# Weights and norm vectors handed over in other layouts, and the last weight roundings at another place

## The edit

All weights come in pieces whose float32 rows are 2 KB and contiguous, so each row is written as 1 KB of bf16. Before, the gate and up units were written in rows of 512 B (256 columns), the windowed-query weights `Wqb` by eight transfers in rows of 128 B (64 columns), the windowed K and V weights `Wkvb` in rows of 512 B; these now have 1 KB rows, and `Wqb` is one transfer. Units and weights whose rows had 1 KB keep them, with a contiguous source. The two norm vectors `norm_mix` and `norm_ffn` come as 128 x 8 and are read by partitions instead of element by element. The rounding of units 30 to 41 moves from Y and W of tile 0 to the first twelve gate-and-up jobs of tile 0. Units wait in seven groups of six, not in four groups of 8, 10, 12 and 12.

```diff
@@ -540,15 +540,12 @@
 
     x = din("x", [SEQ, D])
     meta = din("meta_tokens", [NMETA, D])
-    w_in = din("w_in", [D, PROJ_W])
-    w_ba = din("w_branch_a", [512, D])
-    w_bb = din("w_branch_b", [512, D])
-    w_out = din("w_out", [D, D])
-    w_g = din("w_ff_gate", [D, DFF])
-    w_u = din("w_ff_up", [D, DFF])
-    w_d = din("w_ff_down", [DFF, D])
-    n_mix = din("norm_mix", [D])
-    n_ffn = din("norm_ffn", [D])
+    w_k, w_v, w_q, w_qb = [din(n, [8, 128, 512]) for n in ("w_k", "w_v", "w_q", "w_qb")]
+    w_kvb = din("w_kvb", [4, 128, 512])
+    w_units = din("w_units", [UNITS, 4, 128, 512])
+    w_gates = din("w_gates", [4, 8, 128, 512])
+    n_mix = din("norm_mix", [128, 8])
+    n_ffn = din("norm_ffn", [128, 8])
     n_fin = din("norm_final", [D])
     lam_in = [din(n, [64]) for n in ("lambda_q1", "lambda_k1", "lambda_q2", "lambda_k2")]
     subln_d = din("subln_gain", [128])
@@ -670,7 +667,7 @@
     v_ss, p_ss, p_rs2, p_rsf = sem("v_ss"), sem("p_ss"), sem("p_rs2"), sem("p_rsf")
     d_wk, d_wkvb, d_wv, d_wq, d_wqb, d_wg = sem("d_wk"), sem("d_wkvb"), sem("d_wv"), sem("d_wq"), sem("d_wqb"), sem("d_wg")
     t_first, a_first, v_first = sem("t_first"), sem("a_first"), sem("v_first")
-    d_kst, d_vst, d_qst, d_scr = sem("d_kst"), sem("d_vst"), [sem("d_qst0"), sem("d_qst1")], [sem(f"d_scr{i}") for i in range(4)]
+    d_kst, d_vst, d_qst, d_scr = sem("d_kst"), sem("d_vst"), [sem("d_qst0"), sem("d_qst1")], [sem(f"d_scr{i}") for i in range(7)]
     d_tab, d_q, d_kv = sem("d_tab"), [sem("d_q0"), sem("d_q1")], [sem("d_kv0"), sem("d_kv1")]
     t_s, v_b, a_p, t_pv, v_g = sem("t_s"), sem("v_b"), sem("a_p"), sem("t_pv"), sem("v_g")
     v_y = sem("v_y")
@@ -729,9 +726,7 @@
 
     def scr_group(u):
 
-        return 0 if u < 8 else 1 if u < 18 else 2 if u < 30 else 3
-
-    SCR_ALL = (8, 10, 12, 12)
+        return u // 6
 
     def units_done(st):
 
@@ -777,7 +772,7 @@
                 elif kind == "Q":
                     pe.wait_ge(d_wq, 16)
                 elif kind == "QB":
-                    pe.wait_ge(d_wqb, 128)
+                    pe.wait_ge(d_wqb, 16)
             if jb["j"] >= 6:
                 back = jobs1[jb["j"] - 6]
                 if back["on"] == "a":
@@ -1294,50 +1289,26 @@
         po.memset(vst[:, :, :, 128:129], 1.0).then_inc(p_ones, 1)
         po.memset(Vmeta[:, :, 128:129], 1.0).then_inc(p_ones, 1)
         po.memset(Vb[:, :, :, 64:65], 1.0).then_inc(p_ones, 1)
-        po.dma_start(out=Wk[:], in_=w_in[:, 512:1024].rearrange("(c p) n -> p c n", p=128)).then_inc(d_wk, 16)
+        po.dma_start(out=Wk[:], in_=w_k.rearrange("c p n -> p c n")).then_inc(d_wk, 16)
         def load_weights(k):
 
             if k == 0:
-                po.dma_start(out=Wkvb[:], in_=w_in[:, 2048:2304].rearrange("(c p) n -> p c n", p=128)).then_inc(d_wkvb, 16)
+                po.dma_start(out=Wkvb[:].rearrange("p (a b) n -> p a (b n)", b=2), in_=w_kvb.rearrange("c p n -> p c n")).then_inc(d_wkvb, 16)
             elif k == 1:
-                po.dma_start(out=Wv[:], in_=w_in[:, 1024:1536].rearrange("(c p) n -> p c n", p=128)).then_inc(d_wv, 16)
+                po.dma_start(out=Wv[:], in_=w_v.rearrange("c p n -> p c n")).then_inc(d_wv, 16)
             elif k == 2:
-                po.dma_start(out=Wq[:], in_=w_in[:, 0:512].rearrange("(c p) n -> p c n", p=128)).then_inc(d_wq, 16)
+                po.dma_start(out=Wq[:], in_=w_q.rearrange("c p n -> p c n")).then_inc(d_wq, 16)
             else:
-                for g in range(2):
-                    for r in range(4):
-                        po.dma_start(out=Wqb[:, :, r * 128 + g * 64:r * 128 + (g + 1) * 64],
-                                     in_=w_in[:, 1536 + (g * 4 + r) * 64:1536 + (g * 4 + r + 1) * 64].rearrange("(c p) d -> p c d", p=128)
-                                     ).then_inc(d_wqb, 16)
+                po.dma_start(out=Wqb[:], in_=w_qb.rearrange("c p n -> p c n")).then_inc(d_wqb, 16)
 
         def load_wg(j):
-            po.dma_start(out=Wg[:, :, j * 512:(j + 1) * 512],
-                         in_=w_in[:, 2304 + j * 512:2304 + (j + 1) * 512].rearrange("(c p) n -> p c n", p=128)).then_inc(d_wg, 16)
+            po.dma_start(out=Wg[:, :, j * 512:(j + 1) * 512], in_=w_gates[j].rearrange("c p n -> p c n")).then_inc(d_wg, 16)
 
         def cast_unit(u):
 
-            if u < 4:
-                wsrc = (w_ba, w_bb)[u % 2]
-                po.dma_start(out=w_scr[u].rearrange("p (c n) -> p c n", n=512),
-                             in_=wsrc[:, (u // 2) * 512:(u // 2 + 1) * 512].rearrange("(c p) n -> p c n", p=128)
-                             ).then_inc(d_scr[scr_group(u)], 16)
-            elif u < 8:
-                half, part = (u - 4) // 2, u % 2
-                po.dma_start(out=w_scr[u].rearrange("p (c n) -> p c n", n=512),
-                             in_=w_out[part * 512:(part + 1) * 512, half * 512:(half + 1) * 512].rearrange("(c p) n -> p c n", p=128)
-                             ).then_inc(d_scr[scr_group(u)], 16)
-            elif u < 30:
-                pair, sel = (u - 8) // 2, u % 2
-                wsrc = (w_g, w_u)[sel]
-                po.dma_start(out=w_scr[u].rearrange("p (c n) -> p c n", n=256),
-                             in_=wsrc[:, pair * 256:(pair + 1) * 256].rearrange("(c p) n -> p c n", p=128)
-                             ).then_inc(d_scr[scr_group(u)], 16)
-            else:
-                half, kk = (u - 30) // 6, (u - 30) % 6
-                nf = 4 if kk < 5 else 2
-                po.dma_start(out=w_scr[u, :, 0:nf * 512].rearrange("p (c n) -> p c n", n=512),
-                             in_=w_d[kk * 512:kk * 512 + nf * 128, half * 512:(half + 1) * 512].rearrange("(c p) n -> p c n", p=128)
-                             ).then_inc(d_scr[scr_group(u)], 16)
+            n = 2 if u in (35, 41) else 4
+            po.dma_start(out=w_scr[u][:, 0:n * 512].rearrange("p (c n) -> p c n", n=512),
+                         in_=w_units[u][0:n].rearrange("c p n -> p c n")).then_inc(d_scr[u // 6], 16)
 
         po.wait_ge(p_half, 1)
         for kb in range(33):
@@ -1418,12 +1389,11 @@
                 T, blk = st[1:]
                 po.wait_ge(a_sqf, T * 4 + blk + 1)
                 root(stt[:, 4 + blk, 2:3], stt[:, 4 + blk, 0:1], EPS).then_inc(p_rsf, 1)
-            elif k == "W" and st[1] == 0 and st[3:] == (1, 1):
-                cast_unit(38 + st[2])
+            elif k == "gu" and st[1] == 0 and st[3:] == (0, 1) and st[2] < 12:
+                po.wait_ge(t_job, ring[st[:4]]["j"] + 1)
+                cast_unit(30 + st[2])
             elif k == "Y" and st[3] == 1:
                 T, f = st[1:3]
-                if T == 0:
-                    cast_unit(30 + f)
                 slot, use = gate_slot(T, f)
                 po.wait_ge(v_free, freed(st))
                 po.tensor_tensor(out=mT[:, f, :], in0=sgG[slot][:, 0, :], in1=sgG[slot][:, 1, :], op=ALU.add).then_inc(p_m, 1)
@@ -1438,13 +1408,13 @@
         load_block(1)
         sp.dma_start(out=ident[:], in_=ident_d).then_inc(d_id, 16)
         load_block(2)
-        sp.dma_start(out=gmix[:], in_=n_mix.rearrange("(c p) -> p c", p=128), allow_slow_non_contiguous=True).then_inc(d_id, 16)
+        sp.dma_start(out=gmix[:], in_=n_mix).then_inc(d_id, 16)
         load_block(3)
         load_block(4)
 
         def load_consts():
             sp.dma_start(out=cst[:], in_=cst_d).then_inc(d_const, 16)
-            sp.dma_start(out=gffn[:], in_=n_ffn.rearrange("(c p) -> p c", p=128), allow_slow_non_contiguous=True).then_inc(d_const, 16)
+            sp.dma_start(out=gffn[:], in_=n_ffn).then_inc(d_const, 16)
             sp.dma_start(out=gfin[:], in_=n_fin.partition_broadcast(128)).then_inc(d_const, 16)
             sp.dma_start(out=subln[:], in_=subln_d.partition_broadcast(128)).then_inc(d_const, 16)
             sp.dma_start(out=esink[:], in_=sink_d.partition_broadcast(128)).then_inc(d_const, 16)
@@ -1487,7 +1457,7 @@
             w = u % UNITS
             n = 1024 if w in (35, 41) else 2048
             if u < UNITS:
-                sp.wait_ge(d_scr[scr_group(u)], 16 * SCR_ALL[scr_group(u)])
+                sp.wait_ge(d_scr[scr_group(u)], 16 * 6)
             sp.dma_start(out=Wr[u % NW][:, 0:n], in_=w_scr[w][:, 0:n]).then_inc(d_w[u % NW], 16)
 
         def load_gates(T, f):
@@ -1568,16 +1538,51 @@
     return nc
 
 
+def by_rows(w):
+
+    w = w.reshape(w.shape[0] // 128, 128, w.shape[1]).transpose(1, 0, 2).reshape(128, -1)
+    return np.ascontiguousarray(w.reshape(128, -1, 512).transpose(1, 0, 2))
+
+
+def unit_layout(w_in, w_ba, w_bb, w_out, w_g, w_u, w_d):
+
+    units = [None] * UNITS
+    for q in range(2):
+        for br in range(2):
+            units[2 * q + br] = by_rows((w_ba, w_bb)[br][:, q * 512:(q + 1) * 512])
+    at = 4
+    for half in range(2):
+        for part in range(2):
+            units[at] = by_rows(w_out[part * 512:(part + 1) * 512, half * 512:(half + 1) * 512])
+            at += 1
+    for pair in range(11):
```

(25 more changed lines are left out.)

## The computation

```python
proj = rms_norm(h, norm_mix) @ w_in            # 1024 x 4352: qa ka va qb kb vb ga gb
y_a = differential_attention(qa, ka, va, ...)  # 4 heads, 16 meta tokens + 4096 keys
y_b = windowed_gqa(qb, kb, vb, sink)           # 8 heads, 2 kv heads, window 128
merged = sigmoid(ga) * (y_a @ w_branch_a) + sigmoid(gb) * (y_b @ w_branch_b)
h = h + merged @ w_out
z = rms_norm(h, norm_ffn)
h = h + (silu(z @ w_ff_gate) * (z @ w_ff_up)) @ w_ff_down   # d_ff = 2816
return rms_norm(h, norm_final)[:, N_META:]
```

## Baseline

| | before |
|---|---|
| median of 3 runs | 2664.8 us (2662.19 to 2674.5) |
| the profiled execution: time, span | 2692.48 us, 2690.7 us (core 4) |
| spans of the 8 cores | 2654.5 to 2690.7 us, granted clock 0.975 to 0.988 |
| PE busy | 2521.5 us, 94% |
| ACT, DVE, POOL busy | 51%, 39%, 16% |
| chain that ended last | PE 82%, DMA 8%, DVE 3% |
| DMA queue of GpSimd | 59744 packets, 85.39 MB, 16.5% of 16 engines |
| DMA queue of SyncE | 104304 packets, 308.48 MB, 35.3% |

### Its profile

How to read it: one execution, slowest core, us unless ns; L and a number is a source line. 1 busy time by engine, 2 the same in 40 slices (tenths; PEclk the granted TensorE clock), 3 DMA queues, 4 the chain that set the end, 5 groups by cost and what they waited for, 6 DMA issues and landing times.

```text
span 2690.7 us, 50653 instructions; the slowest of 8 cores (2654.5 to 2690.7 us)
## 1 busy us (share of the span) xinstructions
PE 2521.5 (94%) x17296; PEld 1220.5 (45%) x17296; DVE 1049.5 (39%) x1899; ACT 1365.9 (51%) x2334; POOL 440.7 (16%) x596
## 2 busy tenths in 40 slices
PE   5999989899799999999999999999999999999898
PEld 2444434344344444444444444444444444444333
DVE  3333201012343454345444543453444354435532
ACT  2222246465366556656565666556655655655211
POOL 3011012012210221122112211221131122102200
PEclk9889989999899999999999999999999999999999
DMA  9966387955883363346234532543264336322542
GB/s 187 188 133 142 85 215 165 184 144 195 191 162 99 142 212 116 97 146 228 99 99 160 198 115 83 198 173 108 82 221 147 110 101 244 123 93 79 212 131 96
DMA packets 164290, 397.10 MB, mean 148 GB/s; under 512 B 23936, under 2 KB 72832, under 8 KB 159952
## 3 DMA queue, kind: packets, MB, share of 16 engines
q1 hardware_dynamic: 104304, 308.48, 35.3%
q0 software_dynamic: 59744, 85.39, 16.5%
HBM read 357.09 MB, written 88.64 MB: 166 GB/s over the span
## 4 chain that ended last, share of the span: by engine, by line
PE 82%; DMA 8%; DVE 3%; issue 2%; ACT 2%; POOL 1%; SPq 1%; DVEq 0%; ACTq 0%; POOLq 0%
PE psf L958 23%; PE psf L973 12%; PE psf L881 12%; PE psf L855 8%; PE psf L913 5%; DMA g_scr<-gst 5%; PE psf L937 4%; PE psf L925 4%; PE psf L816 2%; PE psf L789 2%; PE psf L801 2%; PE psf L813 2%; PE psf L862 2%; PE psf L865 1%; PE psf L887 1%
## 5 line engine op out<-in xcount | busy, mean ns | idle before, releaser
L1038 ACT ACTIVATE Pt<-psf,cst 128x512 bf16<-128x512 f32 x1160 | 733.8, 684 | 354.8 <-PE psf L855 351.8
L958 PE MATMUL psf<-mT,Wr 128*128 128x512 bf16 x2816 | 702.3, 381 | 8.2 <-DVE tg L1267 3.9
L1041 ACT ACTIVATE Pt<-psf 128x512 bf16<-128x512 f32 (+1 forms) x572 | 322.4, 591 | 362.3 <-DVE psf L1155 218.8
L881 PE MATMUL psf<-kvv,Pt 128*128 128x129 bf16 x5664 | 442.1, 222 | 22.8 <-DVE ybb L1198 7.3
L881 PEld LDWEIGHTS psf<-kvv,Pt 128*128 128x128 bf16 x5664 | 368.1, 98 | 187.7 <-issue 68.2
L958 PEld LDWEIGHTS psf<-mT,Wr 128*128 128x128 bf16 x2816 | 239.3, 98 | 300.0 <-issue 96.5
L973 PE MATMUL psf<-Wr,hidT 128*128 128x512 bf16 x1408 | 352.9, 380 | 0.5 <-issue 0.2
L855 PE MATMUL psf<-qt,kvk 64*128 64x512 bf16 x1416 | 277.1, 387 | 26.1 <-ACT Pt L1041 13.3
L913 PE MATMUL psf<-Zt,Wg 128*128 128x512 bf16 x1024 | 257.9, 388 | 21.6 <-ACT gst L1050 21.6
L1267 DVE SCALAR_TENSOR_TENSOR tg<-tg,psf 128x512 f32<-128x512 f32 x176 | 120.7, 686 | 308.0 <-ACT tg L1068 308.0
L1155 DVE SCALAR_TENSOR_TENSOR psf<-wtab,psf 128x512 f32<-128x512 f32 x256 | 165.0, 690 | 114.1 <-PE psf L855 113.7
(11 more groups left out here) (116 smaller groups left out, 2119.1 us busy)
## 6 DMA issues: line engine op xcount, KB each, us to landing
Wr<-w_scr SPq DMA_DIRECT2D x320, 512.0 KB, 4.2
g_scr<-gst SPq DMA_DIRECT2D x128, 256.0 KB, 5.0
sgG<-g_scr SPq DMA_DIRECT2D x64, 512.0 KB, 12.3
kvv<-v_scr POOLq DMA_DIRECT2D x16, 1032.0 KB, 8.3
xt<-x SPq DMA_DIRECT2D x32, 512.0 KB, 7.2
kvk<-k_scr POOLq DMA_DIRECT2D x16, 1024.0 KB, 5.3
h<-x SPq DMA_DIRECT2D x32, 512.0 KB, 5.6
out<-h SPq DMA_DIRECT2D x32, 512.0 KB, 3.2
```

What stands on the lines that cost most here:

```text
L881: ins = pe.matmul(PS3[:, ob, oo:oo + 129], lhsT=Pt[n % 2][:rows, s, qb * 128:(qb + 1) * 128], rhs=va, start=(it["first"] and ri % 3 == 0), ...
L958: ins = pe.matmul(bank(rbank(name)), lhsT=w[:, c * 256 + f % 2 * 128:c * 256 + (f % 2 + 1) * 128], rhs=mT[:, c, :], start=(c == 0), stop=( ...
L1038: act.activation(out=Pt[n % 2][:, half, :], in_=PS3[:, sbank(n, half), :], func=AF.Exp, scale=0.125, bias=cst[:, col:col + 1]).then_inc(a_ ...
L1041: act.activation(out=Pt[n % 2][:rows, half, :], in_=PS3[:rows, sbank(n, half), :], func=AF.Exp, scale=0.125).then_inc(a_p, 1)
```

## On the chip

The kernel now needs 0.66% less time.

| | before | after |
|---|---|---|
| median of 6 runs | 2663.5 us | 2651.0 us |
| ratio | | 0.9934, 95% interval 0.9909 to 0.9960 |
| profiled execution: time, span | 2692.48, 2690.7 us | 2652.23, 2650.5 us |
| spans of the 8 cores | 2654.5 to 2690.7 us | 2633.5 to 2650.5 us |
| packets of GpSimd's queue | 59744 | 40688 |

The kernel is 0.66% faster (0.4 to 0.9%), about 17.6 us of 2663.5 by the ratio (10.7 to 24.2); the medians of the table differ by 12.5 us. The forecast was 2636 us, about 28 us less than before; the time lies inside the range, and the gain is about six tenths of the forecast one.

What follows compares the result with a forecast made beforehand. The prediction took the kernel as bound by TensorE, busy 94% of the span, with only its waits to win: 9 + 4.6 + 12 + 6 = 31.6 us, less 3 us, giving 2636 us, range 2616 to 2657 us.

Steps and rivals of the forecast that it cites:

- Step 1: Kernel start: norm vector stored by partitions lands near 6 us, 9 us less; windowed-query weights in one transfer end a 4.6 us wait.
- Step 2: Merge of tile 0: moving twelve down-weight roundings to the feed-forward leaves about 12 us of TensorE's 13.9 us wait to win.
- Step 3: Gate projections: half as many rows from the 22 gate and up roundings may save 6 us of 18.5 us TensorE waits.
- Step 4: Feed-forward: 3 us taken off the gain because the moved transfers delay unit loads.
- The rival: Denser start keeps clock at 0.81 150 us longer (28 us), roundings starve weight ring (30 us): about 2691 us; slower, chance 0.04.

## Review

### Why the prediction was right in direction and range, and too large

**The main cause.** The gain comes from the place of the twelve roundings of the down weights. Beside the branch and output projections of tile 0 (the merge) they filled the DMA engines (share 1.02) while SyncE loaded the last gates; that load took 31.99 us and TensorE waited 13.9 us in one piece. Moved beside gate-and-up, they leave the stretch from the first branch matmul to the first gate-and-up matmul at 57.1 us instead of 72.2 us (sums of two medians of 8 cores), with a share of 0.64. With only this move made, the kernel took 0.9939 of the time before (0.9916 to 0.9961), the whole change 0.9934. With everything else kept and only the move undone it took 0.9985 (0.9970 to 0.9999), and the wait was back at 15.8 us in one piece. All the rest of the change together, with its seven groups of units, which no run tests apart, is thus worth 0.15%. The load of the last gates waits for none of these roundings. GpSimd does both the roundings' issues, 0.7 us each, and the additions that TensorE waits for, but it stood idle itself for 13.99 us before the last addition, until the gates had landed. So what the two share is the DMA engines. The Trainium skill states on the page "DMA: Bandwidth & Descriptors", under "Issuing engines are not separate DMA queues", that transfers started by any engine "ultimately run on the same 16 DMA engines and interleave with each other"; the load that took 31.99 us beside the roundings and 18.86 us with the move alone agrees with it.

**Step 1, the start: 9 us from the norm vector and 4.6 us from the windowed-query weights. Mis-sized; it gave 5.4 us.** The prediction let the vector land near 6 us once it was read by partitions. Issued at 2.9 us, it took 10.6 us in the changed kernel instead of 13.8 us (medians of 8 cores), so it landed only 3.2 us earlier. The mistake was to read the 14.11 us of its row as the price of its 4-byte elements: about 9 us of it was waiting. Read by partitions and issued ahead of the blocks of x, the vector took 1.6 us from issue to landing; in its old place, behind two blocks of x and beside the first weights, the same transfer took 11.56 us. Read by element again with nothing else changed, it moved the first K matmul from 27.8 to 32.2 us, so its layout is worth 4.4 us there. With it issued ahead of all else, the first block of x was scaled at 11.86 us instead of 14.64 us and the first K matmul did not move (27.7 us), because the refill of its buffer then took 10.04 us instead of 4.44 us.

The second half of this step treated the wait of 4.6 us as fixed and independent of the first. The wait is a race between the projections that come earlier and the landing of the weights. The old form of the load did cost: with its eight transfers and 128 B rows put back in the changed kernel the first matmul on these weights starts at 67.3 instead of 58.0 us, after a wait of 12.42 us. But the earlier start of K used part of it up: 4.2 us of wait are left on the slowest core of the changed kernel (0.3 us on another), and with the vector read by element, so that K started at 32.2 us, there was none on any core. The two terms may not be added. The 5.4 us are of one execution; another kernel with the same start, the one with the roundings put back, ended the first stage only 2.7 us earlier than before. The sign was that the DMA engines are full in the first 60 us: share 1.15 before, 1.00 after.

The Trainium skill gives, on the page "DMA: Bandwidth & Descriptors" under "Specifications", 512 B as the least size for line rate. The packet records here agree with it up to 512 B and still gain 22% beyond: in median engine time a row of 128 B written by a rounding transfer moves 4.0 bytes per ns (128/32), one of 512 B 8.5 (512/60), one of 1024 B 10.4 (1024/98).

**Step 2, the merge: 12 us. Right, and a little small.** It gave 15.1 us: the stretch to the first output-projection matmul fell from 40.2 to 27.1 us, that from there to gate-and-up from 32.0 to 30.0 us. The prediction took 12 us off the one wait of 13.9 us. On the slowest core of each kernel all waits for the merged gates fell from 19.1 to 5.5 us, and the 20 output-projection matmuls right behind the wait took 7.16 us before and 4.48 us after, with a granted clock in the merge of 0.86 and 0.97: 13.6 + 2.7 = 16.3 us, where the stretch became 16.2 us shorter on these two cores (73.3 to 57.1 us).

**Step 3, the gate stage: 6 us from rows of 1 KB. This step failed.** The gate stage is 3.7 us shorter in the changed kernel (351.6 to 347.9 us), but it stays at 346.4 us when the gate and up units are written in 512 B rows again, and it is 347.6 us in the kernel before with only the roundings moved. The cause named cannot be seen in the time. Half as many rows did not mean half the work: a row of 512 B took 60 ns of an engine and one of 1 KB 98 ns, so the roundings' share of the engines fell only from 36.6% to 29.5 to 31.2%. Nor was the wait for the gate buffers mainly due to the rows: in the median of 8 cores it was 20.0 us before, 14.5 us in the changed kernel, 16.1 us with the 512 B rows back and 17.1 us in the kernel before with only the roundings moved. The prediction also counted 22 roundings in this stage, where 19 run (19456 rows, 1024 for each). Whether the rows are worth the odd microsecond stays open, as the stage scatters by more.

**Step 4, 3 us lost to the moved transfers. Not there.** From gate-and-up to the down projection of tile 0 it takes 126.7 us in every kernel run. The reason given was not the right one: the prediction took this stretch for one with a DMA share of 0.30, which it has only further on. In the 80 us to which the roundings moved the share was 0.52 before and is 0.96 now. The engines are as full as in the merge, but no core has a wait of TensorE there that ends on a transfer; it is busy 78.57 of 80 us. That the move cost nothing is thus right for another reason than a low share would give.

**The rival, the clock and a starved weight ring.** The way to a slower kernel was 150 us more at a clock of 0.81 and 30 us of waits for the weight ring. Neither came: no core of the changed kernel waits for a weight unit at all. The clock of 0.81 in the first stage that the prediction leaned on was that of two cores in one execution: the other cores had 0.98 to 1.00 from 60 to 240 us, and all cores of the changed kernel 0.97 to 1.00. These two cores ended the first stage at 333 us, the others at 299 to 307 us; that difference is no effect of the change.

**The sum.** Forecast 28.6 us, of which 13.6 from the start, 12 from the merge, 6 from the gates, less 3. Measured by milestones 5.4 from the start and 15.1 from the merge, 20.5 together, and by the times of the slowest core 17.6 us (10.7 to 24.2). The direction and the range held; the size was off by the start and the gates, and the 3 us more from the merge and the 3 us taken off for nothing hid part of it. The faster time by over 0.5% came out as forecast, but its interval reaches down to 0.4%.

### What to carry to other kernels

Read the time from issue to landing as waiting plus work: a small load behind or beside large ones looks dear and gives back only a part when its own shape is mended. Where the DMA share of a stretch is near 1, waits that end on transfers are a race between arrival and demand, and two of them are not added. First look for background transfers beside a load that TensorE waits for, and move them to a stretch where no wait ends on a transfer, even if they fill the DMA engines there: here the share was 0.96 and TensorE lost nothing. That alone gave a ratio of 0.9939; all the rest, the better layouts included, gave 0.9985.

### What was not expected of the hardware

A rounding transfer costs 32, 60 and 98 ns of an engine (medians) for rows of 128, 512 and 1024 B, so from 512 B to 1 KB the number of rows buys only a fifth, from 128 B to 1 KB a factor of 2.6. One transfer of 1 MB with 1 KB rows took 34.65 us from issue to landing at the start of the kernel, issued behind the other weights and beside the loads of x. A load of 4 KB took 1.6 us when it was issued first and 11.56 us behind two blocks of x. And putting one small load ahead moved the delay to another: with the norm vector first, the refill of x grew from 4.44 to 10.04 us and the first matmul stayed where it was.
